# The RMS norms of a two-layer trunk: root and reciprocal per token column, spread by a product with the identity

## The chip, the cores and the metric

One core of a Trainium2 chip runs the whole program. The metric is the device time of one execution in microseconds (us). Names of engines in the rows: PE is TensorE, DVE VectorE, ACT ScalarE, POOL GpSimd, SP SyncE, which here only issues transfers.

## The reference

Two layers work on 512 latent and 256 context tokens of width 1024. Each layer is a half-step SwiGLU network, a token mix (differential attention, a convolution module and a Fourier mix, fed by one input projection and joined by one output projection), and a second half-step network. Ahead of each of the three stands an RMS norm over the width, with a gain, a scale and a shift:

```
def rmsnorm(x, g):
    xf = x.astype(jnp.float32)
    y = xf * lax.rsqrt(jnp.mean(xf * xf, axis=-1, keepdims=True) + EPS)
    return (y * g.astype(jnp.float32)).astype(x.dtype)

def ffn_sublayer(s, m, i, g, wg, wu, wd):
    h = modulate(rmsnorm(s, g), m[3 * i], m[3 * i + 1])
    return s + 0.5 * m[3 * i + 2] * swiglu(h, wg, wu, wd)

h = modulate(rmsnorm(x, p['g_mix']), mx[3], mx[4])
u = h @ p['w_in']
```

In the last layer the context tokens drop out after the attention's keys and values. A last RMS norm on the latent tokens gives the output. All is in float32.

## The kernel before

The stream of tokens lies transposed in SBUF: `xT` has 8 chunks of 128 channels on the partitions, and the tokens run along the free axis. Each large product is split into high and low parts, so that one product of the reference is three on TensorE (`mm3`, lines 1202 to 1204): high by high, low by high, high by low. The weights come by DMA, ScalarE writes their high part and VectorE their low part.

The norms are numbered by `q`: 0 to 2 in layer 0, 3 to 5 in layer 1, and 6 at the end. A norm works on two pieces of the tokens. For `q` from 0 to 4 the first piece is the 256 context tokens and the second the 512 latent tokens. For 5 and 6 they are the two halves of the latent tokens, of 256 each. For one piece the steps are these:

- As TensorE ends a chunk `j` of the projection ahead of the norm, VectorE adds it to `xT` (`add_one`, line 2425, and `add_out`, line 3006), and ScalarE squares it (`square`, line 1812).
- GpSimd adds the squares of the chunks 1 to 7 to those of chunk 0 (`sqsum`, line 1194), one after the other.
- TensorE multiplies `sqsum` by a matrix of ones (`stat`, line 1225). That sums over the partitions and leaves the same sum on all 128 of them, a row of 256 or 512 tokens.
- ScalarE takes the root of that row (`root`, line 1820), and VectorE the reciprocal (`over_rms`, line 2296) into `rstd`, 128 partitions by 256 or 512 tokens.
- Chunk by chunk VectorE multiplies `xT`, the scale `amul` and `rstd` to `tn` (`scaled`, line 2306), ScalarE adds the shift and writes `h_hi` (`high`, line 1843), and VectorE writes `h_lo` (`low`, line 2317). TensorE waits for each chunk (`wait_h`) in the first pass that uses the piece.

Norm 6 is already in another form: its sums are made with the tokens on the partitions, one column for 128 tokens (`stat_column`, line 1227), in which the last three chunks of squares are not added by GpSimd but summed in the product itself. Root and reciprocal of such a column work on two elements of each partition (lines 1827 and 2761).

The order of the work on each engine is written out by hand, the same at each run. The eight banks of PSUM are given out by a class `Plan` before the program is built: it goes through TensorE's outputs in their order and takes the next bank for each, so an output waits for the one eight places ahead of it. The first pass behind norms 1 and 4 makes the attention's keys for the context tokens: four banks at once, and for each chunk four products of three. Behind norm 3 it makes two gate and two up columns, four banks as well. Behind norms 2 and 5 the first pass takes the gate columns alone, and the up columns come in a pass of their own. A pass waits for all its banks before its first product:

```
for h in heads:
    wait_bank(pe, ("K", l, h, s))
for k in range(KD):
    if s == 1 and k == 4:
        stat(q, 0)
    if heads[0] == 0:
        wait_h(q, k, s)
```

On VectorE the end of a feed-forward network stands in this order: the low part of a weight tile (`split(nxt[1])`, line 2290), `add_one(2)` of the second piece, the reciprocal of the first, and then `add_one(3)`, `scaled(0)`, `add_one(4)`, `scaled(1)` and so on up to `add_one(7)` and the chunks that are left.

Of the kernel before, what the change touches and what calls it, by code (L numbers as in the profile page):

```python
# [37 lines left out]
DEPTH = 2  # L38
# [88 lines left out]

def square_order(q):
# [82 lines left out]
class Plan:  # L211


    def __init__(self):
        self.n = 0
        self.bank = 0
        self.uses = [0] * 8
        self.slots = {}
# [14 lines left out]
    def slot(self, key, bank=None):  # L233
        if bank is None:
            bank = self.bank
            self.bank = (bank + 1) % 8
        self.slots[key] = (self.n, bank, self.uses[bank])
        self.n += 1
        self.uses[bank] += 1

# [95 lines left out]
    def second_stat(self, f, key):  # L336

        w = STAT_AT[f] and STAT_AT[f][0][0]
        if f and key == (w, f, 0, 0, last_slots(f)[0]):
            q = (0, 2, 3, 5)[f]  # L340
            self.slot(("stat", q, seg_order(q)[1]))

    def ffn(self, f):
# [42 lines left out]
        for s in (first, second):  # L386
            for j in range(KD):
                self.slot(("d", f, NG - 1, j, s))
                if s == second and j == FIRST_STAT[f]:
                    self.slot(("stat", after, seg_order(after)[0]))  # L390
        for m in range(TILE // CHUNK):
            self.used(("D", f, NG - 1, m), ("d", f, NG - 1, 2 * m + 1, second))
        if after % 3 != 0:
            self.slot(("stat", after, seg_order(after)[1]))

# [5 lines left out]
    def mix(self, l):  # L401
# [80 lines left out]
        for v, s in out_order(l):  # L482
            for c in range(2):
                self.slot(("out", l, 2 * v + c, s))
                if (v, c, s) == (2, 0, seg_order(3 * l + 2)[1]):
                    self.slot(("stat", 3 * l + 2, seg_order(3 * l + 2)[0]))
            self.used(("out", l, v), ("out", l, 2 * v + 1, s))
# [20 lines left out]
def trunk(nc, a):  # L508
# [4 lines left out]
    with ctx:  # L513
# [139 lines left out]
        rstd_col = at("rstd_col", [128, LAT // 128], F, E + 8 * S3)  # L653
        sq_last = at("sq_last", [128, 2, 3, LAT // 2], F, N + 2 * S3)
        std_col = at("std_col", [128, LAT // 128], F, E + 8 * S3 + 32)
# [188 lines left out]
        def addcount(q, s, j):  # L844

            o = square_order(q)
            last = ADDED if q == 3 * DEPTH else KD
            return 14 * q + sum(1 for x in o[:o.index((s, j)) + 1] if 0 < x[1] < last)

        def square_of(q, s, j):  # L850
# [4 lines left out]
            return sq_last[:, o // n, j % 3, :] if q == 3 * DEPTH else sq[:, j % 2, o:o + n]  # L855

# [249 lines left out]
        def _(pool):  # L1106
# [69 lines left out]
            for q in range(3 * DEPTH + 1):  # L1176
# [9 lines left out]
                for s, j in square_order(q):  # L1186
                    if j == 0 or (q == 3 * DEPTH and j >= ADDED):
# [23 lines left out]
        def _(pe):  # L1211
# [8 lines left out]
            def stat(q, s):  # L1220
# [6 lines left out]
            def stat_column(q, s):  # L1227

                o, n = PIECES[s][:2]
                wait_bank(pe, ("stat", q, s))  # L1230
                pe.wait_ge(squares_added, addcount(q, s, ADDED - 1))
                pe.wait_ge(sq_done, sqcount(q, s, KD - 1))
                for t in range(n // 128):
# [89 lines left out]
            def ffn(f):  # L1323
# [73 lines left out]
                def gate_up_first():  # L1397
# [3 lines left out]
                    for s in (first, second):  # L1401
# [5 lines left out]
                        for ws, cs_ in passes:  # L1407
# [5 lines left out]
                            for k in range(KD):  # L1413
                                if (ws, k) == STAT_AT[f] and s == first:
                                    stat(q, second)
# [1745 lines left out]
```

## Time and profile before

| | |
|---|---|
| median of 3 runs | 2639.59 us (2637.05 to 2640.52) |
| the profiled execution | 2639.41 us, of which its span from the first to the last instruction is 2637.5 us |
| busy PE | 2554.7 us, 97% of the span |
| busy DVE, ACT, POOL | 79%, 38%, 6% |
| mean granted clock of TensorE | 0.993 of full speed |

TensorE is busy nearly all the time, and the other engines are not. What one microsecond of an edit is worth is therefore read at the places where TensorE stands still, or where it gets more to do.

### The profile page before, as it was taken

Reading aid. Unit: us, or ns where it says so; the run is one execution under the profiler, and the core shown is the slowest. Engines: PE = TensorE matmul, PEld = TensorE weight load, DVE = VectorE, ACT = ScalarE, POOL = GpSimd, SP = SyncE. Lnnn points to the kernel's source line nnn. Section 1 sums busy time; section 2 is a strip of 40 time slices with the busy share of each in tenths; the row PEclk is TensorE's granted clock in tenths of the full one; section 3 lists DMA queues with packets and bytes.
Section 4 is the critical chain, followed back from the end, with each engine's and each line's share of the span. In section 5 each row is a group of like instructions: output and inputs, shape, how many; then the busy total and the mean of one; then the engine's idle time right before and its main releaser. Section 6 shows DMA issues by size and latency. Waiting matters only on the chain. (4 is left out here: it accounts for less than half of the span.)

```text
span 2637.5 us, 42698 instructions
## 1 busy us (share of the span) xinstructions
PE 2554.7 (97%) x15356; PEld 2362.2 (90%) x15356; DVE 2072.4 (79%) x3414; ACT 1013.5 (38%) x1854; POOL 164.0 (6%) x314
## 2 busy tenths in 40 slices
PE   6999999999997999999999899999998998999999
PEld 4899999988975889999999799999997876989998
DVE  6688888887958388888888888777768956688885
ACT  4333432333147333432332433234324246444443
POOL 2000000020003200000000200000002003100001
PEclk8999999999999999999999999999999999999999
DMA  8134323332111113333334123343232201223332
GB/s 295 59 126 134 118 91 115 124 104 64 55 57 49 33 56 102 119 93 116 123 103 136 46 92 120 96 132 119 91 104 70 88 23 48 76 85 108 100 100 80
DMA packets 192362, 253.97 MB, mean 96 GB/s; under 512 B 7279, under 2 KB 130269, under 8 KB 192221
## 3 DMA queue, kind: packets, MB, share of 16 engines
q1 hardware_dynamic: 192220, 252.07, 30.1%
q8 instruction: 91, 1.49, 0.2%
q14 instruction: 51, 0.41, 0.0%
HBM read 249.95 MB, written 2.10 MB: 96 GB/s over the span
## 5 line engine op out<-in xcount | busy, mean ns | idle before, releaser
L1202 PE MATMUL ps<-h_hi,w_hi 128*128 128x384 f32 (+2 forms) x2368 | 790.7, 334 | 21.8 <-DVE h_lo L2317 15.4
L1204 PE MATMUL ps<-h_hi,w_lo 128*128 128x384 f32 (+2 forms) x2368 | 785.5, 332 | 0.0
L1203 PE MATMUL ps<-h_lo,w_hi 128*128 128x384 f32 (+2 forms) x2256 | 749.6, 332 | 0.0
L1202 PEld LDWEIGHTS ps<-h_hi,w_hi 128*128 128x128 f32 x2368 | 449.3, 190 | 53.8 <-issue 22.3
L1204 PEld LDWEIGHTS ps<-h_hi,w_lo 128*128 128x128 f32 x2368 | 449.4, 190 | 20.8
L1203 PEld LDWEIGHTS ps<-h_lo,w_hi 128*128 128x128 f32 x2256 | 428.1, 190 | 19.3 <-issue 1.0
L1802 ACT ACTIVATE w_hi<-raw 128x512 fp32r<-128x512 f32 x464 | 279.6, 626 | 418.9 <-PE ps L1204 325.2
L2459 DVE TENSOR_TENSOR w_lo<-raw,w_hi 128x512 fp32r<-128x512 f32 x464 | 307.4, 684 | 15.0 <-ACT w_hi L1802 14.9
L1202 PE MATMUL ps<-t_hi_all,w_hi 128*128 128x384 f32 x864 | 292.0, 338 | 0.0
L1204 PE MATMUL ps<-t_hi_all,w_lo 128*128 128x384 f32 x864 | 292.0, 338 | 0.0
L1203 PE MATMUL ps<-t_lo_all,w_hi 128*128 128x384 f32 x864 | 291.9, 338 | 0.0
L2382 DVE SCALAR_TENSOR_TENSOR side_acc<-side_raw,ccol,side_acc 128x512 f32<-128x512 f32 x364 | 257.9, 744 | 7.8 <-DMA side_raw<-in_w_ada 7.6
L2577 DVE SCALAR_TENSOR_TENSOR xT<-ps,gate,xT 128x384 f32<-128x384 f32 (+3 forms) x400 | 180.7, 503 | 82.7 <-PE ps L1204 82.6
L1802 ACT ACTIVATE w_hi<-w_sum 128x512 fp32r<-128x512 f32 x216 | 133.4, 626 | 229.9 <-DVE w_sum L925 122.6
L1202 PE MATMUL ps<-even_hi_all,w_hi 128*128 128x384 f32 (+2 forms) x576 | 197.6, 343 | 2.2 <-DVE even_lo_all L2556 2.2
L1204 PE MATMUL ps<-even_hi_all,w_lo 128*128 128x384 f32 (+2 forms) x576 | 195.1, 339 | 0.0
L1203 PE MATMUL ps<-even_lo_all,w_hi 128*128 128x384 f32 (+2 forms) x576 | 194.4, 337 | 0.0
L1194 POOL TENSOR_TENSOR sqsum<-sqsum,sq 128x256 f32<-128x256 f32 (+1 forms) x84 | 86.9, 1038 | 1685.7 <-ACT sq L1812 1680.6
L2459 DVE TENSOR_TENSOR w_lo<-w_sum,w_hi 128x512 fp32r<-128x512 f32 x216 | 147.5, 683 | 19.6 <-ACT w_hi L1802 19.6
L1202 PEld LDWEIGHTS ps<-t_hi_all,w_hi 128*128 128x128 f32 x864 | 162.2, 188 | 0.0
L1203 PEld LDWEIGHTS ps<-t_lo_all,w_hi 128*128 128x128 f32 x864 | 162.2, 188 | 0.0
L1204 PEld LDWEIGHTS ps<-t_hi_all,w_lo 128*128 128x128 f32 x864 | 162.2, 188 | 0.0
(276 smaller groups left out, 3996.2 us busy)
## 6 DMA issues: line engine op xcount, KB each, us to landing
side_raw<-in_w_ada SPq DMA_DIRECT2D x240, 256.0 KB, 2.7
raw<-in_w_ffn_gate SPq DMA_DIRECT2D x44, 1024.0 KB, 5.4
raw<-in_w_ffn_up SPq DMA_DIRECT2D x44, 1024.0 KB, 5.4
raw<-in_w_ffn_down SPq DMA_DIRECT2D x44, 1024.0 KB, 5.0
raw<-in_w_in SPq DMA_DIRECT2D x14, 1024.0 KB, 5.3
ada_buf<-in_w_ada SPq DMA_DIRECT2D x12, 1024.0 KB, 13.3
raw<-in_w_out SPq DMA_DIRECT2D x8, 1024.0 KB, 5.5
raw<-in_w_in SPq DMA_DIRECT2D x8, 512.0 KB, 7.1
```

Of the source, the lines that this page charges most:

```text
L1194: nc.gpsimd.tensor_tensor(sqsum[:, o:o + n], sqsum[:, o:o + n], square_of(q, s, j), ALU.add)\
L1202: mm(out, wh, xh, start=start, stop=False, skip_group_check=reopened)
L1203: mm(out, wh, xl, start=False, stop=False, skip_group_check=reopened)
L1204: return mm(out, wl, xh, start=False, stop=stop, skip_group_check=reopened)
L1802: act_fn(ring_part(w_hi, key(g)), part_source(key(g)), ACT.Copy).then_inc(w_hi_done, 1)
L2382: ins = stt(out=side_acc[:, v, :], in0=side_raw[k % 2][:], scalar=c, in1=side_acc[:, v, :], op0=ALU.mult, op1=ALU.add)
L2459: tt(ring_part(w_lo, key(g)), part_source(key(g)), ring_part(w_hi, key(g)).bitcast(F), ALU.subtract)\
L2577: ins = stt(out=xT[:, j, o:o + n], in0=ps[:, bank_of(key(x)), at_:at_ + n], scalar=gate[:, f // 2, i, j, v:v + 1], in1=xT[:, j, o:o + n], ...
```

## The change

For the norms 1 to 5 the sum of squares takes the column form of norm 6. GpSimd adds the chunks 1 to 6, and the squares of chunk 7 go straight to TensorE. Root and reciprocal work on 2 columns (256 tokens) or 4 (512). A new step `spread` on TensorE then brings the reciprocals back into a row on all partitions: for each 128 tokens one product, with the column repeated 128 times as the weights and the identity as the moving side, into a bank of PSUM. `scaled` reads that bank in place of `rstd`. The bank is taken from `Plan`'s round, and whoever gets it next waits until the eighth `tn` of the piece is done (`held`, `spread_before`). Norm 0 keeps its form; norm 6 does what it did.

```diff
+def added(q):
+    return ADDED if q == 3 * DEPTH else KD - 1 if q else KD
...
+    def spread(self, q, s):
+        self.slot(("spread", q, s))
+        bank = self.slots[("spread", q, s)][1]
+        self.uses[bank] -= 1
+        self.held[bank] = (q, s)
...
                 if s == second and j == FIRST_STAT[f]:
                     self.slot(("stat", after, seg_order(after)[0]))
+                if s == second and j == FIRST_STAT[f] + 1 and after < 3 * DEPTH:
+                    self.spread(after, seg_order(after)[0])
...
             k0 = key if g is None else key(g)
             use = plan.slots[k0][2]
+            if k0 in plan.spread_before:
+                assert it is None
+                q, s = plan.spread_before[k0]
+                pe.wait_ge(t_done, hcount(q, KD - 1, s))
...
                 o, n = PIECES[s][:2]
                 wait_bank(pe, ("stat", q, s))
-                pe.wait_ge(squares_added, addcount(q, s, KD - 1))
-                mm(pt(("stat", q, s), n), ones[:], sqsum[:, o:o + n], start=True, stop=True).then_inc(products, 1)
...
+                pe.wait_ge(squares_added, addcount(q, s, added(q) - 1))
...
                 pe.wait_ge(sq_done, sqcount(q, s, KD - 1))
                 for t in range(n // 128):
                     out = ps[:, bank_of(("stat", q, s)), t:t + 1]
                     at_ = slice(o + 128 * t, o + 128 * t + 128)
                     mm(out, sqsum[:, at_], ones[:, 0:1], start=True, stop=False, skip_group_check=True)
-                    for j in range(ADDED, KD):
+                    for j in range(added(q), KD):
                         last = mm(out, square_of(q, s, j)[:, 128 * t:128 * t + 128], ones[:, 0:1],
                                   start=False, stop=j == KD - 1, skip_group_check=True)
+                last.then_inc(products, 1)
+
+            def spread(q, s):
+                o, n = PIECES[s][:2]
+                wait_bank(pe, ("spread", q, s))
+                pe.wait_ge(rstd_ready, rstd_number(q, s))
+                for t in range(n // 128):
+                    row = rstd_col[:, o // 128 + t:o // 128 + t + 1].to_broadcast([128, 128])
+                    last = mm(ps[:, bank_of(("spread", q, s)), 128 * t:128 * t + 128], row, ident[:], start=True, stop=True,
+                              skip_group_check=True)
                 last.then_inc(products, 1)
...
                         if s == 1 and k == 4:
                             stat(q, 0)
+                        if s == 1 and k == 5:
+                            spread(q, 0)
...
                 o, n = PIECES[s][:2]
+                if q:
+                    root_column(q, s)
+                    return
...
                 wait_freed(dve, ("stat", q, s))
+                if q:
+                    t, nt = o // 128, n // 128
+                    dve_.reciprocal(rstd_col[:, t:t + nt], std_col[:, t:t + nt]).then_inc(rstd_ready, 1)
+                    return
...
-                    stt(out=tn[:, j % 2, o:o + n], in0=xT[:, j, o:o + n], scalar=amul[:, q // 3, q % 3, j, v:v + 1],
-                        in1=rstd[:, o:o + n], op0=ALU.mult, op1=ALU.mult).then_inc(t_done, 1)
+                    if q and j == 0:
+                        wait_products(dve, ("spread", q, s))
+                    stt(out=tn[:, j % 2, o:o + n], in0=pt(("spread", q, s), n) if q else rstd[:, o:o + n],
+                        scalar=amul[:, q // 3, q % 3, j, v:v + 1], in1=xT[:, j, o:o + n], op0=ALU.mult, op1=ALU.mult)\
+                        .then_inc(t_done, 1)
```

The spread of a first piece stands one chunk of the projection behind its sum, that of a second piece one chunk `k` of the next pass behind it. Elsewhere the diff does the same at the other places where a norm's sums stand (in the output projection, and in the first pass of a feed-forward network), and it counts `rstd_ready` over all norms.

On TensorE, at the end of the first network of layer 1 (norm 4, second piece of the last down projection, chunks 2 to 4), there stood before:

```order
7617 L1204 MATMUL ps<-even_hi_all,w_lo 128x512
7618 L1225 MATMUL ps<-sqsum,ones 128x256 [waits squares_added,bank_free7]
7619 L1202 MATMUL ps<-even_hi_all,w_hi 128x512 [waits bank_free0]
7620 L1203 MATMUL ps<-even_lo_all,w_hi 128x512
7621 L1204 MATMUL ps<-even_hi_all,w_lo 128x512
7622 L1202 MATMUL ps<-even_hi_all,w_hi 128x512
7623 L1203 MATMUL ps<-even_lo_all,w_hi 128x512
7624 L1204 MATMUL ps<-even_hi_all,w_lo 128x512
7625 L1202 MATMUL ps<-even_hi_all,w_hi 128x512 [waits bank_free1]
```

One product with the ones followed chunk 2, and chunk 4 followed chunk 3 at once. At the same place there stands now, where `ident,rstd_col` is the spread:

```order
7664 L1234 MATMUL ps<-even_hi_all,w_lo 128x512
7665 L1262 MATMUL ps<-ones,sqsum 128x1 [waits sq_done,squares_added,bank_free3]
7666 L1264 MATMUL ps<-ones,sq 128x1
7667 L1262 MATMUL ps<-ones,sqsum 128x1
7668 L1264 MATMUL ps<-ones,sq 128x1
7669 L1232 MATMUL ps<-even_hi_all,w_hi 128x512 [waits bank_free4]
7670 L1233 MATMUL ps<-even_lo_all,w_hi 128x512
7671 L1234 MATMUL ps<-even_hi_all,w_lo 128x512
7672 L1232 MATMUL ps<-even_hi_all,w_hi 128x512
7673 L1233 MATMUL ps<-even_lo_all,w_hi 128x512
7674 L1234 MATMUL ps<-even_hi_all,w_lo 128x512
7675 L1275 MATMUL ps<-ident,rstd_col 128x128 [waits rstd_ready,bank_free5]
```

Four narrow products took the place of one, and chunk 4 now stands behind two products that wait for `rstd_ready`, which VectorE raises. They write bank 5. The first product of the next pass, the keys of the context tokens, stood on TensorE like this before:

```order
7649 L1202 MATMUL ps<-h_hi,w_hi 128x256 [waits bank_free0,bank_free7,bank_free1,bank_free6,h_ready,w_split]
7650 L1203 MATMUL ps<-h_lo,w_hi 128x256
7651 L1204 MATMUL ps<-h_hi,w_lo 128x256
7652 L1202 MATMUL ps<-h_hi,w_hi 128x256
7653 L1203 MATMUL ps<-h_lo,w_hi 128x256
```

And now:

```order
7701 L1232 MATMUL ps<-h_hi,w_hi 128x256 [waits bank_free5,bank_free6,t_done,bank_free7,bank_free4,h_ready,w_split]
7702 L1233 MATMUL ps<-h_lo,w_hi 128x256
7703 L1234 MATMUL ps<-h_hi,w_lo 128x256
7704 L1232 MATMUL ps<-h_hi,w_hi 128x256
7705 L1233 MATMUL ps<-h_lo,w_hi 128x256
```

The banks moved on, the second head got bank 5, which the spread has filled, and with it the first product of the whole pass got a wait for `t_done`. On VectorE, around the reciprocal of the same piece, there stands now:

```order
2094 L2338 TENSOR_TENSOR w_lo<-raw_53,w_hi 128x2048 [waits w_hi_done]
2095 L2480 SCALAR_TENSOR_TENSOR xT<-ps,gate,xT 128x512 [waits products]
2096 L2346 RECIPROCAL rstd_col<-std_col 128x2 [waits bank_free3]
2097 L2480 SCALAR_TENSOR_TENSOR xT<-ps,gate,xT 128x512 [waits products]
2098 L2360 SCALAR_TENSOR_TENSOR tn<-ps,amul,xT 128x256 [waits products]
2099 L2480 SCALAR_TENSOR_TENSOR xT<-ps,gate,xT 128x512 [waits products]
```

The order of VectorE is the one before: the reciprocal still comes behind the weight tile and `add_one(2)`. What is new is its width, two elements, and that the first `tn` waits for TensorE's spread.

## Rows read from the trace of the kernel before

**Rows 1.** The page, part 1: busy us (share of the span) xinstructions.

```profile
PE 2554.7 (97%) x15356; PEld 2362.2 (90%) x15356; DVE 2072.4 (79%) x3414; ACT 1013.5 (38%) x1854; POOL 164.0 (6%) x314
```

**Rows 2.** PE's waits: who, for whom, us in total, times, longest us.

```profile
PE ps L1202 <- DVE h_lo L2317: 15.4, 9, 2.3
PE ps L1225 <- POOL sqsum L1194: 4.9, 5, 1.8
```

**Rows 3.** Timeline of PE at norms 2, 4, 5: start, us, instruction [idle before <-releaser].

```profile
944.54 1.10 PE L1225 MATMUL ps<-sqsum,ones 128*128 128x512 f32 x2 [0.68 <-POOL sqsum L1194]
...
1993.35 0.67 PE L1225 MATMUL ps<-sqsum,ones 128*128 128x256 f32 x2 [0.80 <-POOL sqsum L1194]
...
2003.07 0.36 PE L1202 MATMUL ps<-h_hi,w_hi 128*128 128x256 f32 x1 [2.08 <-DVE h_lo L2317]
...
2019.11 0.53 PE L1202 MATMUL ps<-h_hi,w_hi 128*128 128x512 f32 x1 [1.99 <-DVE h_lo L2317]
...
2280.59 0.67 PE L1225 MATMUL ps<-sqsum,ones 128*128 128x256 f32 x2 [1.81 <-POOL sqsum L1194]
```

**Rows 4.** Timeline of DVE at norm 4, and POOL's last add beside it.

```profile
1993.80 2.29 DVE L2290 TENSOR_TENSOR w_lo<-raw,w_hi 128x2048 fp32r<-128x2048 f32 x1 [1.86 <-ACT w_hi L1791]
...
1996.67 1.74 DVE L2296 RECIPROCAL rstd<-std 128x256 f32<-128x256 f32 x1
...
2001.43 1.49 DVE L2317 SCALAR_TENSOR_TENSOR h_lo<-tn,mod,h_hi 128x256 fp32r<-128x256 f32 x1
...
2007.25 0.74 DVE L2425 SCALAR_TENSOR_TENSOR xT<-ps,gate,xT 128x512 f32<-128x512 f32 x1
...
2008.81 1.50 DVE L2306 SCALAR_TENSOR_TENSOR tn<-xT,amul,rstd 128x256 f32<-128x256 f32 x1
...
2011.65 0.48 DVE L2306 SCALAR_TENSOR_TENSOR tn<-xT,amul,rstd 128x256 f32<-128x256 f32 x1
...
2013.29 3.35 DVE L2296 RECIPROCAL rstd<-std 128x512 f32<-128x512 f32 x1
...
2008.73 1.29 POOL L1194 TENSOR_TENSOR sqsum<-sqsum,sq 128x512 f32<-128x512 f32 x1 [1.69 <-ACT sq L1812]
```

**Rows 5.** Timeline of DVE at norms 1 and 3: the weight tile ahead.

```profile
576.03 2.29 DVE L2290 TENSOR_TENSOR w_lo<-raw,w_hi 128x2048 fp32r<-128x2048 f32 x1 [1.86 <-ACT w_hi L1791]
...
1461.26 2.29 DVE L2290 TENSOR_TENSOR w_lo<-raw,w_hi 128x2048 fp32r<-128x2048 f32 x1 [2.15 <-ACT w_hi L1791]
```

**Rows 6.** Windows of PE: stretch, length, busy (xrecords), granted clock, DMA share, GB/s.

```profile
585.29:592.60 7.31, 7.31 (x49) 0.77 1.17 315
613.99:624.87 10.88, 10.88 (x50) 1.00 0.43 131
1487.35:1509.69 22.34, 22.34 (x96) 1.00 0.22 71
2012.40:2016.72 4.32, 4.32 (x38) 1.00 0.02 5
2019.11:2042.59 23.48, 23.48 (x97) 0.93 0.20 60
2623.86:2625.57 1.71, 1.71 (x19) 1.00 0.00 0
2627.52:2628.41 0.89, 0.89 (x10) 1.00 0.00 0
```

**Rows 7.** One line of DVE: duration ns min/median/max, first and last start.

```profile
L2761 DVE RECIPROCAL rstd_col<-std_col x2: 153/154/155, 2627.7 to 2631.6; 128x2 f32<-128x2 f32 x2
```

**Rows 8.** Groups of DVE by shape: busy us, mean ns | idle before.

```profile
L2306 DVE SCALAR_TENSOR_TENSOR tn<-xT,amul,rstd 128x512 f32<-128x512 f32 x40 | 29.5, 751 | 1.1
L2425 DVE SCALAR_TENSOR_TENSOR xT<-ps,gate,xT 128x512 f32<-128x512 f32 x24 | 17.9, 744 | 4.4 <-PE ps L1204 4.3
```

**Rows 9.** Timeline of ACT ahead of layer 1's first scores.

```profile
2132.38 0.38 ACT L2048 ACTIVATE xN<-ps 128x256 f32<-128x256 f32 x1 [2.49 <-PE ps L1204]
```

**Rows 10.** Timeline of PE at the same place.

```profile
2132.27 1.56 PE L1681 MATMUL ps<-kT,qT 64*128 64x384 f32 x8
```

More of the change, by code:

```diff
@@ L217, in __init__ @@
         self.uses = [0] * 8
+        self.held = {}
+        self.spread_before = {}
         self.slots = {}
@@ L239, in slot @@
         self.uses[bank] += 1
+        if bank in self.held:
+            self.spread_before[key] = self.held.pop(bank)
+    def spread(self, q, s):
[3 more added lines that the diff above has]
+        self.held[bank] = (q, s)
     def tile(self, key, split=True):
@@ L341, in second_stat @@
             self.slot(("stat", q, seg_order(q)[1]))
+            self.spread(q, seg_order(q)[1])
     def ffn(self, f):
@@ L394, in ffn @@
             self.slot(("stat", after, seg_order(after)[1]))
+            self.spread(after, seg_order(after)[1])
     def score(self, l, i):
@@ L486, in mix @@
                     self.slot(("stat", 3 * l + 2, seg_order(3 * l + 2)[0]))
+                if (v, c, s) == (2, 1, seg_order(3 * l + 2)[1]):
+                    self.spread(3 * l + 2, seg_order(3 * l + 2)[0])
             self.used(("out", l, v), ("out", l, 2 * v + 1, s))
@@ L846, in addcount @@
             o = square_order(q)
-            last = ADDED if q == 3 * DEPTH else KD
-            return 14 * q + sum(1 for x in o[:o.index((s, j)) + 1] if 0 < x[1] < last)
+            done = sum((added(p) - 1) * 2 for p in range(q))
+            return done + sum(1 for x in o[:o.index((s, j)) + 1] if 0 < x[1] < added(q))
         def square_of(q, s, j):
@@ L855, in square_of, with rstd_number @@
             return sq_last[:, o // n, j % 3, :] if q == 3 * DEPTH else sq[:, j % 2, o:o + n]
+        def rstd_number(q, s):
+            return 2 * (q - 1) + seg_order(q).index(s) + 1
         NORM_OF = (0, 2, 3, 5)
@@ L1186, in _ @@
                 for s, j in square_order(q):
-                    if j == 0 or (q == 3 * DEPTH and j >= ADDED):
+                    if j == 0 or j >= added(q):
                         continue
@@ L1223, in stat @@
                 wait_bank(pe, ("stat", q, s))
-                pe.wait_ge(squares_added, addcount(q, s, KD - 1))
-                mm(pt(("stat", q, s), n), ones[:], sqsum[:, o:o + n], start=True, stop=True).then_inc(products, 1)
[L1227 to L1231, printed above, removed]
+                pe.wait_ge(squares_added, addcount(q, s, added(q) - 1))
+                if q == 0:
+                    mm(pt(("stat", q, s), n), ones[:], sqsum[:, o:o + n], start=True, stop=True).then_inc(products, 1)
+                    return
                 pe.wait_ge(sq_done, sqcount(q, s, KD - 1))
@@ L1415, in gate_up_first @@
                                     stat(q, second)
+                                if (ws, k - 1) == STAT_AT[f] and s == first:
+                                    spread(q, second)
                                 wait_h(q, k, s)
@@ L1464, in ffn @@
                         if s == second and j == FIRST_STAT[f]:
-                            (stat_column if after == 3 * DEPTH else stat)(after, seg_order(after)[0])
+                            stat(after, seg_order(after)[0])
+                        if s == second and j == FIRST_STAT[f] + 1 and after < 3 * DEPTH:
+                            spread(after, seg_order(after)[0])
             def columns(key, outs, q):
@@ L1562, in mix @@
                             stat(q + 1, seg_order(q + 1)[0])
+                        if slots[0][0] == ("out", l, 5, seg_order(q + 1)[1]):
+                            spread(q + 1, seg_order(q + 1)[0])
             def fourier(l):
@@ L1753, in _ @@
                 if i == 1:
-                    stat_column(3 * DEPTH, seg_order(3 * DEPTH)[1])
+                    stat(3 * DEPTH, seg_order(3 * DEPTH)[1])
                 for half in range(2):
@@ L2755, in ffn @@
                     add_one(j, second)
-            def inverse_rms(s):
-                t, nt = PIECES[s][0] // 128, PIECES[s][1] // 128
-                wait_freed(dve, ("stat", 3 * DEPTH, s))
-                dve_.reciprocal(rstd_col[:, t:t + nt], std_col[:, t:t + nt]).then_inc(rstd_ready, 1)
             def finish():
                 first, second = seg_order(3 * DEPTH)
-                inverse_rms(first)
+                over_rms(3 * DEPTH, first)
                 dve.wait_ge(gain_landed, 16)
@@ L2769, in finish @@
                     if i == 2:
-                        inverse_rms(second)
-                    dve.wait_ge(rstd_ready, i // 2 + 1)
+                        over_rms(3 * DEPTH, second)
+                    dve.wait_ge(rstd_ready, rstd_number(3 * DEPTH, first if i < 2 else second))
                     wait_products(dve, ("xout", t, 0))
```

7 lines of the change are left out of this document (4 added, 3 removed).

## The prediction

> **What bounds the kernel now.** I read the page first. TensorE is busy 97% of the span, VectorE 79% [rows 1]. So an edit pays only where TensorE stands still, or costs where it gets more to do. The list of TensorE's waits comes next: for `h_lo` of VectorE it stood 15.4 us in nine waits, for GpSimd's `sqsum` 4.9 us in five [rows 2]. Those 20.3 us are all the idle time that the norms 1 to 5 leave on it. The timeline of TensorE tells where they lie [rows 3]. The nine are all at norms 1, 3 and 4. At norm 4 it stands 0.80 us ahead of the first sum, 2.08 us ahead of the first pass and 1.99 us ahead of the second. At norms 2 and 5 there is only a wait for GpSimd, 0.68 and 1.81 us. The timeline of VectorE at norm 4 [rows 4] shows why: the reciprocal of the second piece runs 3.35 us, from 2013.29 to 2016.64, and the second pass starts 2.5 us behind it. The reciprocal of the first piece has no idle time before it, so VectorE itself is late there: the weight tile at 1993.80 holds it, not the sum on TensorE.
>
> **What the change removes.** Ten reciprocals of 1.74 or 3.35 us become ten of 0.155 us [rows 4, 7]. That frees VectorE of 1.6 us per piece of 256 and 3.2 us per piece of 512. GpSimd loses its last add of each piece: its wait on TensorE goes at five places (4.9 us). At norms 1, 3 and 4 that frees nothing, since TensorE will stand at the spread right behind, for VectorE. ScalarE's roots get shorter beside VectorE's work and are covered by it. No transfer is moved and no queue but these is passed.
>
> **What it adds on TensorE.** A sum in column form shows at norm 6: 16 records of narrow products take 1.71 us, 0.107 us each, in the stretch from 2623.86 [rows 6]. A piece of 256 needs 2 blocks of 2 products of 2 passes, 8 records or 0.86 us; one of 512 needs 1.71 us. The spread isn't in the trace. Its nearest row is the product with `gain_diag`, also 128 columns in float32 in 2 passes: 8 records in 0.89 us, 0.111 each, in the stretch from 2627.52 [rows 6]. That makes 0.44 us for 256 tokens and 0.89 for 512. The old sum took between 0.3 and 0.67 us for 256 tokens and up to 1.10 for 512 [rows 3], since its last record overlaps what follows; I take 0.45 and 0.86. So TensorE gets 0.85 us more per piece of 256 (six of them) and 1.74 us per piece of 512 (four).
>
> **What `tn` costs from PSUM.** `add_one` has the same operation with one side in PSUM: 744 ns for 512 columns, against 751 for `tn` from SBUF [rows 8]. I take no difference; both bounds are within 10 ns. The Trainium skill (Perfetto Trace Analysis, section Optimizing Scalar/DVE Operations) gives VectorE about 60 ns of access overhead on SBUF and about 125 on PSUM. By that eight `tn` would be 0.5 us later at each of three stages, and the sum 1.6 us higher, 2650.0 as an estimate. The trace does not agree with it.
>
> **Norm 4, step by step.** Up to `add_one(2)` nothing moves. The reciprocal starts at 1996.67 and ends about 1996.85. TensorE starts 0.15 us behind a step of VectorE (`h_lo` ends at 2002.92, the pass starts at 2003.07 [rows 3, 4]). So the spread starts at 1997.0, though TensorE reaches it about 2 us earlier, one chunk behind the sum. This wait is new, and the chunks 4 to 7 of the projection are queued behind it on TensorE, for each of which VectorE waits with an `add_one`. On VectorE the first `tn` now waits for the spread, with those `add_one` behind it; that is 0.6 us after its reciprocal, while before the reciprocal itself took 1.74. The spread ends at 1997.45. Four chunks of 6 products of 512 columns take 4 x 1.36 us, from 48 products in 10.88 us in the stretch from 613.99 [rows 6]; they end at 2002.9. `add_one(7)` starts at 2003.05. From there to the end of the eighth `tn` it took 4.88 us before (2007.25 to 2012.13 [rows 4]). Of this the `tn` at 2008.81 lost 1.02 us (1.50 against 0.48) while GpSimd ran its last add, at 2008.73; that add is gone. That leaves 3.86 us, with 4.88 as the upper bound and about 1 us less than 3.86 as the lower, if the `h_lo` steps meet fewer adds too. The eighth `tn` ends at 2006.9.
>
> This is what the first pass waits for now. The second head's bank is the one that the spread fills, and its wait stands ahead of the first product of all four heads, as the order of instructions shows. Before, the pass began with the first of eight chunks; now it begins with the last `tn`, at 2007.05, against 2003.07. TensorE stands 4.1 us.
>
> Behind such a stand the granted clock fell at norm 1: 48 products took 7.31 us at 0.77 of full speed, where 36 of them take 4.32 at full speed, so 48 take 5.76; the fall, to 1.2 GHz from 2.4 for a part of that stretch, cost 1.55 us [rows 6]. Behind the 1.99 us ahead of norm 4's second pass it fell too (0.93 over 2019.11 to 2042.59), behind the like wait of norm 3 it did not (1.00 from 1487.35 on). With a stand twice as long I take a fall at each of the three stages.
>
> The pass is then 96 products in 11.52 us, the second sum 1.71, its spread 0.89, about 0.1 us of waiting for that spread (one chunk of 1.44 us covers the root and the reciprocal but little is left), and 1.55 for the clock: 15.8 us, to 2022.8. The wait ahead of the second pass goes: `h_lo` comes 2.5 us behind the spread as it came behind the reciprocal, and three chunks of 1.44 us lie between. VectorE needs 1.5 us a chunk and TensorE 1.36, so over seven chunks the 1.8 us of lead are not used up. The second piece's two halves take 2 x 10.88 us, to 2044.6. Before they ended at 2042.59 [rows 6]. Norm 4 loses 2.0 us.
>
> **Norms 1 and 3** repeat this from the weight tile on, at 576.03 and 1461.26 [rows 5]. 50.8 us behind it is 626.8 and 1512.1, against 624.87 and 1509.69 [rows 6]: 2.0 and 2.4 us lost.
>
> **Norms 2 and 5.** Here the banks that the spreads fill come back to passes that begin behind the last chunk anyway, and the first spread is covered by a whole output column. Norm 2: 0.85 + 1.74 + 0.1 - 0.68 = +2.0 us. Norm 5: 2 x 0.85 + 0.1 - 1.81 = 0.0 us.
>
> **Elsewhere.** The ten new slots move the round of banks. In layer 1 the four banks of the first scores come to hold the last Fourier inputs, and the scores wait for all four banks: they started at 2132.27 while ScalarE's copy of the last one ended at 2132.76 [rows 9, 10], so +0.6 us with the 0.15 of a start, or nothing if the next wait takes it up. Norm 0 and norm 6 stay.
>
> **The sum.** 2.0 + 2.0 + 2.4 + 2.0 + 0.0 + 0.6 = 9.0 us. On the profiled execution's 2639.41 us (span 2637.5; 0.2 us under the median of the runs) this makes 2648.4 us.
>
> **Rivals.**
> - *The bank is free in time* (the other side). If the first pass of norms 1, 3 and 4 begins as before, right behind chunk 7 at about 2002.9, each stage gains back 4.1 us of standing and 1.55 of clock: 9.0 - 3 x 5.65 = -8 us, 2631.4 us. Each stage then lies ahead of before, since the wait ahead of the second pass goes. For it: the 3.35 us reciprocal is plainly what the second pass waits for [rows 3, 4]. Against it: the wait for `t_done` in the order. It decides if that stand is under about 2.5 us, without a fall. Chance 0.10.
> - *No difference.* The clock holds (as at 1487.35), the `h_lo` steps meet fewer adds, and the scores' wait is taken up: 9.0 - 3 x 1.55 - 0.6 = 3.8, and up to 3 us less: 2640 to 2643 us. For it: that stretch at 1.00 [rows 6]. Against it: TensorE's added work is sure. Chance 0.12.
> - *The clock falls twice a stage.* The new stand at the spread is 2 us as well, and a fall there slows the chunks that VectorE waits for: 3 x 1.55 more, 2653 us; with GpSimd's adds still in the way of `tn`, 3 x 1.0 on top, 2656 us. Chance 0.18. [...]
> - The forecast keeps 0.60.
>
> **How the numbers follow.** The three runs lie within 0.13%, and what a measurement can tell from no change is about 0.2%, 5.3 us: faster ends at 2634.3, slower begins at 2644.9. Faster is the first rival, 0.09 of its 0.10. Same is nearly all of the second and its margins, 0.12. The rest, 0.79, is slower. The range runs from 2641 (no falls, fewer adds) to 2657 (falls at the spreads, adds in the way); the first rival and little else lies outside.
>
> **What would show it.** Right: at 1997 a wait of about 2 us ahead of the spread at norms 1, 3 and 4; ahead of the first pass one of about 4 us that ends with `tn`, not `h_lo`, and a clock of 0.5 behind it; no wait ahead of the second pass; reciprocals of 0.16 us; narrow products at 0.107 us. Wrong: if the first pass starts with the first `h_lo`, if the spread finds its reciprocals ready, or if the narrow products cost much less than at norm 6.

## The result, and the profile after

The changed kernel takes 2654.28 us (median; 2652.72 to 2658.44) against 2638.43 us before (2636.87 to 2640.52). The ratio is 1.0061, with a 95% interval of 1.0051 to 1.0072: slower by 15.9 us, where 9.0 us were forecast. The time lies inside the range that was stated, 2641 to 2657 us. The profiled execution took 2653.08 us (span 2651.3 us), 13.7 us more than the one before.

Part 1 of the page, in the columns of [rows 1]:

```profile
PE 2565.6 (97%) x15504; PEld 2378.0 (90%) x15504; DVE 2035.9 (77%) x3414; ACT 1010.2 (38%) x1854; POOL 151.9 (6%) x304
```

VectorE and GpSimd have 36.5 and 12.1 us less to do, TensorE 10.9 us more. A wait of TensorE, in which it is idle, is called a stand below. Those that answer to [rows 2]:

```profile
PE ps L1232 <- DVE h_lo L2372: 16.5, 4, 4.6
PE ps L1275 <- DVE rstd_col L2346: 6.3, 3, 2.3
PE ps L1262 <- DVE w_lo L2338: 0.9, 1, 0.9
```

Nine waits for `h_lo`, ahead of the passes of norms 1, 3 and 4 and in them, have become three, but those three are 4.54, 4.60 and 4.53 us long (the fourth of the first line lies elsewhere). Three new waits stand at the spread. Norm 4 on TensorE, beside [rows 3]: the first sum, its spread, the first pass, the second sum, its spread, the second pass.

```profile
2001.59 0.35 PE L1262 MATMUL ps<-ones,sqsum 128*128 128x1 f32 x2
...
2006.12 0.68 PE L1275 MATMUL ps<-ident,rstd_col 128*128 128x128 f32 x4 [2.00 <-DVE rstd_col L2346]
...
2016.92 0.55 PE L1232 MATMUL ps<-h_hi,w_hi 128*128 128x256 f32 x1 [4.53 <-DVE h_lo L2372]
...
2024.81 0.28 PE L1262 MATMUL ps<-ones,sqsum 128*128 128x1 f32 x2
...
2028.03 1.05 PE L1275 MATMUL ps<-ident,rstd_col 128*128 128x128 f32 x8
...
2033.23 0.40 PE L1232 MATMUL ps<-h_hi,w_hi 128*128 128x512 f32 x1
```

The last line has no wait: the stand ahead of the second pass is gone. VectorE at the same place, beside [rows 4]:

```profile
2002.95 2.29 DVE L2338 TENSOR_TENSOR w_lo<-raw,w_hi 128x2048 fp32r<-128x2048 f32 x1 [1.81 <-ACT w_hi L1836]
2005.16 0.75 DVE L2480 SCALAR_TENSOR_TENSOR xT<-ps,gate,xT 128x512 f32<-128x512 f32 x1
2005.82 0.16 DVE L2346 RECIPROCAL rstd_col<-std_col 128x2 f32<-128x2 f32 x1
...
2009.30 0.47 DVE L2372 SCALAR_TENSOR_TENSOR h_lo<-tn,mod,h_hi 128x256 fp32r<-128x256 f32 x1
...
2016.12 0.48 DVE L2360 SCALAR_TENSOR_TENSOR tn<-ps,amul,xT 128x256 f32<-128x256 f32 x1
```

The first `h_lo` is ready at 2009.77 and TensorE's last chunk ends at 2012.39, yet the pass starts at 2016.92, 0.32 us behind the end of the eighth `tn` at 2016.60. The row of TensorE names `h_lo`, but the first one, which its product reads, had long been done. It is the eighth `tn` that the pass waits for; the runs below show it.

The granted clock at the first passes of norms 1, 3 and 4 (columns as in [rows 6]):

```profile
589.13:597.46 8.33, 8.33 (x49) 0.66 0.77 212
1480.00:1489.77 9.77, 9.77 (x60) 0.71 0.01 2
2016.92:2024.81 7.89, 7.89 (x48) 0.70 0.76 207
```

At full speed 48 such products take 5.76 us and 60 take 7.20. The falls of the clock from 2.4 to 1.2 GHz cost 2.6, 2.6 and 2.1 us. The kernel before had falls of its own at these norms: the stretches from 585.29 and 2019.11 in [rows 6], and one behind the stand ahead of norm 1's second pass:

```profile
601.35:613.99 12.64, 12.64 (x49) 0.86 0.01 1
```

The other half of that pass took 10.88 us [rows 6]. The three cost 1.6, 1.7 and 1.8 us. So the clock took 7.3 us at the norms 1, 3 and 4, against 5.0 before, and the stands there are 20.0 us long, against 17.8. The rest of what these norms lose comes from the products that TensorE got in addition.

Where the 13.7 us went is read from one instruction ahead of each place and one behind it, found in both traces. The table says by how many microseconds it comes later now (in brackets its time before and now), and what the place has added:

| place | ahead of it | behind it | added | forecast |
|---|---|---|---|---|
| up to norm 1 | | -0.9 | -0.9 | 0 |
| norm 1 | -0.9 (564.62, now 563.73) | +2.8 (638.81, now 641.61) | +3.7 | +2.0 |
| norm 2 | +2.8 | +4.7 (953.38, now 958.09) | +1.9 | +2.0 |
| norm 3 | +4.7 (1449.58, now 1454.28) | +9.1 (1523.63, now 1532.77) | +4.4 | +2.4 |
| norm 4 | +9.1 (1982.39, now 1991.53) | +12.4 (2042.76, now 2055.19) | +3.3 | +2.0 |
| first scores of layer 1 | +12.4 | +13.2 (2134.84, now 2148.06) | +0.8 | +0.6 |
| norm 5 | +13.3 (2256.24, now 2269.55) | +14.3 (2298.41, now 2312.69) | +1.0 | 0.0 |
| behind norm 5 | +14.3 | +13.8 (2317.49, now 2331.26) | -0.5 | 0 |

### The profile page after: what moved, and what is told of

It is laid out like the page before. It is cut to its first block and busy times, and to the rows that moved or that the text cites. A ratio compares the mean times of both kernels' runs of the same rounds, so it can differ in the third digit from the quotient of the medians.

```text
span 2651.3 us, 42990 instructions
## 1 busy us (share of the span) xinstructions
PE 2565.6 (97%) x15504; PEld 2378.0 (90%) x15504; DVE 2035.9 (77%) x3414; ACT 1010.2 (38%) x1854; POOL 151.9 (6%) x304
## 3 DMA queue, kind: packets, MB, share of 16 engines
q8 instruction: 92, 1.51, 0.2%
## 5 line engine op out<-in xcount | busy, mean ns | idle before, releaser
L1224 POOL TENSOR_TENSOR sqsum<-sqsum,sq 128x256 f32<-128x256 f32 (+1 forms) x74 | 74.7, 1013 | 1688.6 <-ACT sq L1857 1683.7
```

The lines of the kernel that those rows point to most:

```text
L1224: nc.gpsimd.tensor_tensor(sqsum[:, o:o + n], sqsum[:, o:o + n], square_of(q, s, j), ALU.add)\
```

## The experiments

All are edits of the changed kernel except where said. The medians of the kernel before that were run beside them lay between 2639.25 and 2639.82 us. The theory is that the first pass of norms 1, 3 and 4 waits for the bank that the spread holds, and that the clock falls behind that stand. One rival says that VectorE's chunks are late anyway, the other that TensorE's added products are the price.

### A bank that nothing holds

```diff
@@ Plan.slot
             bank = self.bank
+            if bank in self.skip:
+                self.skip.remove(bank)
+                bank = (bank + 1) % 8
             self.bank = (bank + 1) % 8
@@ Plan.spread
         self.held[bank] = (q, s)
+        if s == 1 and q != 2:
+            self.skip.add(bank)
```

> The changed kernel, except that the round of banks passes over the bank of the first piece's spread once at norms 1, 3 and 4, so that the first pass gets four banks that nothing holds. Theory (the held bank is what the first pass waits for): in the changed kernel TensorE stands 4.54, 4.60 and 4.53 us ahead of that pass, and the clock that falls behind it costs 2.7, 2.7 and 2.3 us (48 products of 256 columns in 8.49, 60 in 9.93 and 48 in 8.05 us, against 0.12 us each at full speed). Both go: 13.7 + 7.7 = 21.4 us, 2633 us against 2654.3, and the first pass begins within 0.4 us of the end of the projection's last chunk. The stand of 2 us at the spread stays. Rival 1 (VectorE's late chunks are what counts, the bank only names the wait): the pass begins early, but then stands as long between its chunks, and the time stays within 4 us of 2654. Rival 2 (the clock falls behind the stand at the spread all the same): only the 13.7 us go, 2640.6 us.

2635.87 us; ratio to before 0.9988 (0.9978 to 0.9997). This one edit takes 18.4 us from the changed kernel and puts it on the other side of the kernel before. At norm 4 TensorE does the spread and then the pass, right behind the projection's last product:

```profile
1994.92 0.46 PE L1281 MATMUL ps<-ident,rstd_col 128*128 128x128 f32 x2 [2.01 <-DVE rstd_col L2352]
...
2000.78 0.40 PE L1240 MATMUL ps<-even_hi_all,w_lo 128*128 128x512 f32 x1
2001.03 0.36 PE L1238 MATMUL ps<-h_hi,w_hi 128*128 128x256 f32 x1
```

The held bank was the cause, and VectorE's chunks are not late for the pass. Of the 21.4 us expected 3 are missing. At norm 3 the clock now fell behind the stand at the spread (0.76 over 1464.19 to 1471.40, some 1.5 us), so rival 2 holds for a part. Its trace has two more falls that the changed kernel's has not, at 809 us and behind norm 5.

### The stand filled with products

```diff
@@ first pass of norms 1, 3, 4, behind the wait for its first bank
+    for _ in range(16):
+        mm(pt(slot), w[:, 0, 0:128], w[:, 0:2, :], start=True, stop=True, skip_group_check=True)
```

> The changed kernel with 16 more products of 512 columns (fp32r, some 0.227 us each, 3.6 us) ahead of the first pass of norms 1, 3 and 4, into the bank of its first output, which the pass overwrites. They end before the held bank comes free, so no wait is shorter. Theory (the clock falls because TensorE stands 4.5 us there): it does not fall, and the 2.7, 2.7 and 2.3 us go: 2654.3 - 7.7 = 2646.6 us, with the granted clock at full speed from the spread to the end of the pass. Rival (the narrow products or the stand at the spread bring it down): the fall stays, and the time within 2 us of 2654.

2650.84 us; ratio 1.0042 (1.0027 to 1.0058). It gained 3.4 us, not 7.7. In the trace the pass runs at full speed, but at norms 3 and 4 the clock fell earlier, in the chunks behind the spread's stand. The rows are the chunks behind the spread and the pass, at norm 3 and then at norm 4:

```profile
1469.07:1476.27 7.20, 7.20 (x28) 0.76 0.43 142
1480.61:1487.91 7.30, 7.30 (x60) 1.00 0.01 2
2004.72:2011.93 7.21, 7.21 (x27) 0.76 0.01 2
2016.26:2022.10 5.84, 5.84 (x48) 1.00 1.05 292
```

With the filler ahead of it, the pass's first row names what it waits for:

```profile
2016.26 0.39 PE L1232 MATMUL ps<-h_hi,w_hi 128*128 128x256 f32 x1 [0.52 <-DVE tn L2370]
```

### Both stands filled

```diff
@@ spread, behind the wait for its bank, at norms 1, 3, 4
+    for _ in range(8):
+        mm(ps[:, bank_of(("spread", q, s)), 0:128], ones[:], ident[:], start=True, stop=True, skip_group_check=True)
     pe.wait_ge(rstd_ready, rstd_number(q, s))
```

> As the run with the filled stand ahead of the first pass, and the stand of 2 us ahead of the first piece's spread at norms 1, 3 and 4 is filled too, with 8 products with the identity (float32, 128 columns, 0.222 us each, 1.8 us) into the spread's own bank, which the spread overwrites. Neither wait is shorter. In the run with one stand filled the clock no longer fell behind the pass's stand, but at norms 3 and 4 it fell behind the spread's (1469.82 and 2005.71: 24 products of 512 columns in 7.37 us at norm 4 against 5.83 in the changed kernel), and the time was 2650.8 us. Theory (a stand of 2 us is enough for a fall): with both filled there is none at the three norms, 2 x 1.5 us go, 2647.8 us. Rival (the clock falls there for another reason, such as the narrow products): a fall at two or three of the norms, 2650 us or more.

2646.6 us; ratio 1.0028 (1.0018 to 1.0038). The same four stretches:

```profile
1467.73:1473.39 5.66, 5.66 (x28) 1.00 0.58 185
1477.85:1485.14 7.29, 7.29 (x60) 1.00 0.00 0
2001.88:2007.54 5.66, 5.66 (x28) 1.00 0.00 0
2012.03:2017.89 5.86, 5.86 (x49) 1.00 1.15 296
```

No fall is left at the three norms, and the run is 7.7 us faster than the changed kernel. So the clock fell there because TensorE stood still, not for the products that were added. This is not what the clock adds to the loss against the kernel before, which had falls of 5.0 us at these norms itself: without any, the changed kernel is still 7 us slower, by waits and work.

### The column form at norms 2 and 5 alone

```diff
-                if q:
+                if q in COLS:            # COLS = (2, 5), in root, over_rms, scaled, stat, spread
```

> The column form at norms 2 and 5 alone; norms 1, 3 and 4 are as in the kernel before (row of reciprocals, all squares added on GpSimd). Theory: what is left is the added work of TensorE less GpSimd's wait there, which the two traces put at +1.9 us for norm 2 and +0.1 us for norm 5: 2638.4 + 2.0 = 2640.4 us, 0.08% slower, which is no difference that can be told. All the rest of the 15.8 us belongs to norms 1, 3 and 4. Rival (the added products cost in some way that the stages do not show, such as a clock that falls later): it is slower by 4 us or more.

2642.1 us; ratio 1.0013 (1.0004 to 1.0022), 2.9 us slower. The expectation put norm 5 at +0.1 us, but the table shows +1.0, and with norm 2's +1.9 this makes 2.9. The agreement is partly luck: in this run's own trace norm 5 costs 2.0 us, as the clock fell there, and other places give some back. Why norm 5 loses at all is in the changed kernel's trace, where its second sum still waits (1.81 us before, [rows 3]):

```profile
2293.92 0.38 PE L1262 MATMUL ps<-ones,sqsum 128*128 128x1 f32 x2 [0.93 <-DVE w_lo L2338]
```

It stands behind the wait for the weight tile `U` of the next pass, whose low part VectorE ends at 2293.87; GpSimd's add used to end later and hid it.

### The last chunk on TensorE alone, in row form

This run is the kernel before with one edit:

```diff
-                mm(pt(("stat", q, s), n), ones[:], sqsum[:, o:o + n], start=True, stop=True).then_inc(products, 1)
...
+                mm(pt(("stat", q, s), n), ones[:], sqsum[:, o:o + n], start=True, stop=False)
+                mm(pt(("stat", q, s), n), ones[:], sq[:, 1, o:o + n], start=False, stop=True).then_inc(products, 1)
```

> The kernel before with one part of the change: at norms 1 to 5 the squares of chunk 7 go to TensorE, as a second product with the ones, and GpSimd adds one chunk less. Root, reciprocal and scaling keep their row form, and there is no spread. Theory: the waits for GpSimd at norms 2 and 5 go (0.68 and 1.81 us), at norms 1, 3 and 4 the wait for VectorE takes their place, and the second products cost 0.45 us for 256 tokens and 0.86 for 512 where no wait covers them: norm 2 +0.6, norm 5 -0.9, norms 1, 3 and 4 +0.9 each for the second piece: +2.4 us, 2640.8, no difference that can be told. Rival (the sum is the dear part of the change): +6 us or more. Rival on the other side (GpSimd's last add slows VectorE's tn, 1.50 against 0.48 us at 2008.81 of the kernel before; without it the first pass comes earlier): norms 1, 3 and 4 gain 1 us each, 2635.4 us.

2636.28 us; ratio 0.9990 (0.9981 to 0.9999). The expected 2.4 us of loss did not come; the time lies at the rival on the other side. Without GpSimd's last add the stand ahead of norm 4's second pass is 0.84 us, not 1.99, and norm 1's is the same; at norm 3 it stays, with 2.27 us. This part of the change does not make it slower.

### The spread copied to SBUF

The spread no longer holds its bank until the eighth `tn`; the copy frees it:

```diff
@@ ScalarE, behind the root
+    wait_products(act, ("spread", q, s))
+    act_fn(rstd[:, o:o + n], pt(("spread", q, s), n), ACT.Copy).then_inc(bank_free[bank], 1)
@@ scaled
-    in0=pt(("spread", q, s), n)
+    in0=rstd[:, o:o + n]
```

> The changed kernel, but ScalarE copies each spread from PSUM to SBUF as soon as it is there, frees its bank with that, and tn reads the copy. So the first pass meets no held bank, as in the run in which the round passes over it, and tn again has both operands in SBUF, as in the kernel before. In the traces the tn of 256 columns that ran beside an add of GpSimd took 1.23 us on average before (13 of them), 0.48 in the changed kernel (19), and 0.48 where no add ran beside them in both. Theory (the operand in PSUM is what keeps GpSimd's adds out of the way of tn): the tn beside an add take over 0.8 us again; the bank is free, so TensorE's stand ahead of the first pass is under 1.5 us, or as long between its chunks, and with a copy of 0.4 us in the chain the time is 2636 to 2640 us, 2638 as the middle. Rival 1 (GpSimd has fewer adds or other hours, the operand does not matter): tn at 0.48 us beside the adds, 2636.4 us. Rival 2 (the bank was not the cause, the eighth tn is): 2650 us or more.

2636.7 us; ratio 0.9985 (0.9976 to 0.9994). This is a second way to free the bank, with nearly the same gain. In its trace the clock fell behind the stand at the spread at norms 3 and 4. And `tn` is slow again beside GpSimd's adds: the 15 `tn` of 256 columns that overlap an add take 0.95 us on average (0.68 to 1.51), where 19 such in the changed kernel take 0.48 (0.47 to 0.48). One of each: VectorE and GpSimd here,

```profile
2001.56 0.96 DVE L2368 SCALAR_TENSOR_TENSOR tn<-rstd,amul,xT 128x256 f32<-128x256 f32 x1
...
2000.94 1.30 POOL L1221 TENSOR_TENSOR sqsum<-sqsum,sq 128x512 f32<-128x512 f32 x1 [0.95 <-ACT sq L1854]
```

and in the changed kernel:

```profile
2010.35 0.47 DVE L2360 SCALAR_TENSOR_TENSOR tn<-ps,amul,xT 128x256 f32<-128x256 f32 x1
...
2009.73 1.29 POOL L1224 TENSOR_TENSOR sqsum<-sqsum,sq 128x512 f32<-128x512 f32 x1 [0.35 <-ACT sq L1857]
```

The time does not tell the two apart, since VectorE's chunks are ahead of the pass in both.

### The stand at the spread: one chunk later, and a move on VectorE

The free bank stays in the next three. First the spread one chunk later on TensorE:

```diff
-                        if s == second and j == FIRST_STAT[f] + 1 and after < 3 * DEPTH:
+                        if s == second and j == FIRST_STAT[f] + 2 and after < 3 * DEPTH:
```

> The changed kernel with the free bank and the first piece's spread one chunk later on TensorE, without the move on VectorE. Theory: the reciprocal comes when it came (VectorE sets it), TensorE does one chunk of 1.44 us in the stand, which shrinks from 2.0 to 0.56 us; without a stand that long the clock does not fall behind it: 2635.9 - 3 x 1.44 - 1.5 to 3 = 2628.6 to 2630 us. Rival (chunks that come sooner on TensorE only wait for VectorE in the first pass): 2634 us or more.

2633.11 us; ratio 0.9978 (0.9969 to 0.9988). The stand at the spread shrank to 0.62 us (0.90 at norm 3), but some of that came back ahead of the pass:

```profile
1993.16 0.57 PE L1281 MATMUL ps<-ident,rstd_col 128*128 128x128 f32 x3 [0.62 <-DVE rstd_col L2352]
...
1999.06 0.35 PE L1238 MATMUL ps<-h_hi,w_hi 128*128 128x256 f32 x1 [1.03 <-DVE xT L2486]
```

The new wait is for `add_one(6)`, which frees the pass's fourth bank: 3 x 1.03 us, about what is missing to 2630.

The next run has, in place of the late spread, a move on VectorE, which does `add_one(2)` in the 1.8 us in which it waited for ScalarE:

```diff
-                    split(nxt[1])
                     add_one(2, second)
+                    split(nxt[1])
```

> The changed kernel with the free bank and add_one(2) ahead of the weight tile on VectorE, the spread where the change put it. Theory: the reciprocal comes 0.6 to 0.75 us sooner, the stand at the spread shrinks from 2.0 to about 1.3 us at three norms: 2635.9 - 2.2 = 2633.7 us, with falls of the clock behind it as far as a stand of 1.3 us brings them. With the late spread's run this tells the two moves apart: together they gave 9.2 us, the stands alone are 6.3, and what goes beyond is the clock. Rival (the move on VectorE carries most of it): 2629 us or less.

2633.2 us; ratio 0.9974 (0.9965 to 0.9984), as expected; the stands are 1.35, 1.64 and 1.34 us. The third has both:

> The changed kernel with the free bank, and two moves against the stand at the spread: the first piece's spread goes one chunk later on TensorE (behind chunk 4 of the projection, not 3), and VectorE does add_one(2) before the weight tile, in a gap of 1.8 us in which it waited for ScalarE. Theory: the reciprocal comes 0.6 to 0.75 us sooner and TensorE 1.44 us later, so the stand of 2.0, 2.3 and 2.0 us goes, with the falls of the clock behind it: 2635.9 - 6.3 = 2629.6 us. Rival (something else is late by as much: the fourth bank of the pass, which chunk 6 has and add_one(6) frees, or the h_lo): the 2 us come back ahead of or within the first pass, 2633 to 2636 us.

2626.64 us; ratio 0.9952 (0.9938 to 0.9966). Apart the moves give 2.8 and 2.7 us, together 9.2. The move on VectorE brings `add_one(6)` forward too, so the wait that the late spread ran into is gone:

```profile
1987.37 0.68 PE L1281 MATMUL ps<-ident,rstd_col 128*128 128x128 f32 x4
...
1992.38 0.35 PE L1238 MATMUL ps<-h_hi,w_hi 128*128 128x256 f32 x1
```

Neither row has a wait of VectorE, and the granted clock stays at full speed from 47 to 2268 us, where it fell four times in the kernel before. This is 28 us less than the changed kernel. Not all of the 9.2 us is shown to come from the moves: against the run with the free bank alone the traces give 6.8 us to the norms 1, 3 and 4, and 2.9 us to falls of the clock at 751 and 809 us, which that run's trace has and this one has not (1.0 us goes the other way, ahead of norm 1).

With the column form at norms 1, 3 and 4 alone (norm 2 as before, norm 5 in row form with the last chunk on TensorE):

> The run before, with the column form at norms 1, 3 and 4 alone. Norm 2 has the form of the kernel before, and norm 5 the row form with the squares of its last chunk summed on TensorE. Theory: the parts add up. Norm 2 gets back the 1.9 us that the column form cost there, and norm 5 gains the 0.9 us that the last chunk on TensorE should give: 2.8 us less than the run before, 2626.8 us, 0.45% faster than the kernel before. Rival (at norm 2 the row form's slow reciprocal now comes back as a stand, since its stage begins sooner): no less than the run before.

2625.82 us; ratio 0.9950 (0.9937 to 0.9964). The 2.8 us did not come; 0.8 us cannot be told from nothing. In its trace norm 2 costs nothing any more, but a stand of 0.74 us ahead of layer 1's first scores is back, and the clock fell at 2204 us and at the end. That execution took 2628.4 us, the slowest of five, so what the median lost stays open. It is the fastest version run, by no margin that counts.

### What the row form gains from the same moves

These two runs are the kernel before with the move on VectorE, first without and then with the last chunk on TensorE at norms 1, 3, 4 and 5.

> The kernel before (row form at all norms) with one move of the run without stands: VectorE does add_one(2) ahead of the weight tile at norms 1, 3 and 4. It asks how much of the gain of that run needs no column form. Theory: the first piece's reciprocal and all steps behind it come 0.75 us sooner, the stand of 2.1 to 2.3 us ahead of the first pass shrinks by that, the stand of 2 us ahead of the second pass stays with the 3.35 us reciprocal: 2639.5 - 3 x 0.75 = 2637.2 us. Rival (the steps behind it meet GpSimd's adds at other places and lose it again): 2639.5 us, no difference.

2635.98 us; ratio 0.9991 (0.9981 to 1.0000), as expected within 1.2 us. The stand ahead of the second pass stayed with the long reciprocal:

```profile
1998.87 0.36 PE L1236 MATMUL ps<-h_hi,w_hi 128*128 128x256 f32 x1 [1.42 <-DVE h_lo L2383]
...
2014.91 0.62 PE L1236 MATMUL ps<-h_hi,w_hi 128*128 128x512 f32 x1 [1.98 <-DVE h_lo L2383]
```

> The run before, and the squares of the last chunk summed on TensorE at norms 1, 3, 4 and 5, still in row form: all that could be done without the column form. Theory: the last chunk on TensorE alone gave 3.0 us, of which norm 2 had lost 0.55; with the 2.3 us of the moved add_one this is 2639.5 - 3.5 - 2.3 = 2633.7 us, and the column form at norms 1, 3 and 4 (2625.8 us) is worth the other 8 us. Rival (the move alone brings the gain): 2628 us or less.

2638.03 us; ratio 0.9989 (0.9979 to 0.9998). By the medians the two gains do not add up; its first passes stand 1.9 to 2.2 us, and in its trace the clock falls behind two of the three. But four of its ten executions took 2633.2 to 2634.0 us, as expected, and six 2637.8 to 2638.7; the trace is of one of the six. So the median of the row form stays at 2636 us or above. The column form, once its bank and its stand are mended, is worth about 10 us more by the medians, and about 7 against those four executions. Filling the row form's stands with products was not tried.

## Why the prediction was right, and where it was not

**The mechanism** was the forecast one. The first pass of norms 1, 3 and 4 starts with the eighth `tn`, because the second head's bank is the spread's; the bank that is passed over shows it, the copy shows it a second way. The run with the bank passed over is also the first rival made real: 2635.87 us, where that rival named 2631.4. The spread started at 2006.12, which less the 9.14 us of shift is 1996.98; 1997.0 had been worked out. The wait ahead of the second pass went, the scores of layer 1 lost 0.8 us (0.6), norm 2 lost 1.9 (2.0).

**The clock was mis-sized.** I took 1.55 us for a fall, from the stretch at 585.29 [rows 6]. Behind a stand of 4.5 us it cost 2.6, 2.6 and 2.1 us: 2.7 us too little over three norms. The measured time is nearer to the 2653 us of the rival that let it fall twice a stage than to the forecast, but not by that rival's way: behind the spread the chunks of the changed kernel ran at full speed at all three norms, and it was the one fall that cost more. The runs with a filled stand and with a free bank show that it can happen there: in three of six such stretches the clock fell, and in two of three with the copy. The Trainium skill (TensorE: Matmul & The Clock Gate, section HAM oscillation) describes a kernel in which TensorE waits for a transfer between bursts of products, is throttled again each time, and starts each burst slow. The three long stands of the changed kernel agree with it, with 0.66, 0.71 and 0.70 of full speed behind them.

**The stand was 4.5, not 4.1 us**, and the pass began 10.8 us behind the spread's start, not 10.05. The chain from `add_one(7)` to the eighth `tn` was sized well (3.9 us against 3.86), but `add_one(7)` itself came 0.5 us late: the four chunks of products took 5.83 us, not 5.44, and VectorE was still at an `h_lo` when they ended. And the pass starts 0.32 us behind `tn`, not 0.15. The 0.75 us at each of three norms and the 2.7 us of clock are nearly all that the forecast lacks there.

**Norm 5 was wrong.** I let its wait of 1.81 us go altogether and did not ask what is late next: a weight tile, whose low part ends 0.93 us later than TensorE is there. That is the 1.0 us of the table. In other runs it is more. Over 7 us from the second sum of norm 5 the changed kernel and the run with both moves show this:

```profile
2293.92:2300.92 7.00, 7.00 (x58) 1.00 0.49 153
2266.41:2273.41 7.00, 7.00 (x46) 0.76 0.48 152
```

The stand is 0.93 us in both, but in the second the clock fell, some 1.4 us more. Of the nine traces with the column form at norm 5 seven have this fall. The three with the row form and a wait of 0.74 or 0.75 us there have none, and of the two with a wait of 1.81 us one has it. Whether the narrow products have a part in that fall was not tested.

**The added products** cost what was said. The second sum of norm 4 and its spread push the pass back by 1.78 and 0.89 us (1.71 and 0.89 forecast), of which 0.08 each lies in the first product behind them. The old sum pushed it back by 0.86 us, as forecast: its next product came 0.46 us behind it, and the one after that 0.52 us later instead of 0.12:

```profile
2010.36 1.02 PE L1225 MATMUL ps<-sqsum,ones 128*128 128x512 f32 x2
2010.82 0.68 PE L1202 MATMUL ps<-h_hi,w_hi 128*128 128x256 f32 x1
2011.34 0.28 PE L1203 MATMUL ps<-h_lo,w_hi 128*128 128x256 f32 x1
```

At norms 1, 3 and 4 no run shows that they do harm beyond this; at norm 5 that is open.

**`tn` from PSUM** costs what it did: 750 ns for 512 columns, against 751 [rows 8]. By the two figures of the Trainium skill that were weighed there (Perfetto Trace Analysis, section Optimizing Scalar/DVE Operations) it would be some 65 ns longer, as an estimate; the trace after does not show it.

The median moved by 15.9 us and the profiled execution by 13.7; the table explains the second. The other 2 us are where the two traces lie among their runs: the one before is 1.0 us above its median of 2638.43, the one after 1.2 us below its own.

## What to carry to other kernels

A PSUM bank that an engine reads over many instructions belongs outside the round from which the next pass takes its banks, or it must be copied out; one held bank cost a pass 4.5 us of standing and 2 to 3 us of clock. Who shortens a slow instruction on one engine should look for the product that waits there next, and put useful work into that wait: the late spread and the earlier add were worth under 3 us each and 9.2 us together, of which the traces give 6.8 to the three norms. And what a new form gains is only known once the old form has had the moves that it can take.

## What the runs showed of the hardware

VectorE's `tn` with both inputs in SBUF is held up by GpSimd's adds, and with one input in PSUM it is not: 1.23 us against 0.48 for 256 columns (13 and 19 of them beside an add), and 0.95 us when the copy put the input back. I had credited the change only with the last add's 1.02 us. The Trainium skill states it (SBUF — State Buffer, section Who interferes with whom): an instruction of VectorE with two SBUF inputs contends with a GpSimd instruction that reads SBUF, and one with at most one SBUF input, outside the modes that use both ports, does not. The traces agree.

A stand of about 2 us brought the granted clock down in some stretches and left it in others: in the kernel before three of six of 2.0 to 2.4 us did. One of 4.5 us brought it down in all three, and the stretch behind it then ran at 0.66 to 0.71 of full speed on the mean, where [rows 6] has 0.77 behind a shorter one. Products that compute nothing, put into both stands, kept it up and gave back 7.7 us, although the pass still began with the eighth `tn`.
